# Attention in tiles of 128 queries: the value product and the mix of maps move between the first and second score bank

**Profiler page.** One profiled execution on the slowest core, in us unless ns is written; L12 is line 12 of the kernel. 1 busy time (PEld: TensorE's weight loads), 2 busy tenths in 40 slices (PEclk: granted clock), 3 DMA queues, 4 the chain that ended last, 5 costly groups with the idle time before them and its releaser, 6 DMA issues. The chain is left out here.

```text
span 6158.7 us, 86806 instructions
## 1 busy us (share of the span) xinstructions
PE 5368.3 (87%) x26015; PEld 4319.4 (70%) x26016; DVE 3376.4 (55%) x5696; ACT 2249.6 (37%) x3785; POOL 637.5 (10%) x680
## 2 busy tenths in 40 slices
PE   8899999678888869895999998999999889999980
PEld 4789988456666657684777876777777767877770
DVE  3452000267767754364565568565556685565565
ACT  5111111167767720132332345243334453333232
POOL 0000000012212000032000001010000010000005
PEclk9999999789999989897999999999999999999995
DMA  6212121256446233453464469474546795545458
GB/s 222 71 70 76 67 75 70 86 174 219 132 132 216 106 123 118 151 142 119 141 211 142 158 215 329 135 242 148 190 135 231 235 337 172 173 153 193 140 177 276
DMA packets 702730, 1001.54 MB, mean 163 GB/s; under 512 B 36544, under 2 KB 541485, under 8 KB 692563
## 3 DMA queue, kind: packets, MB, share of 16 engines
q1 hardware_dynamic: 639732, 750.95, 36.6%
q0 software_dynamic: 62816, 248.31, 12.7%
HBM read 763.14 MB, written 235.98 MB: 162 GB/s over the span
## 5 line engine op out<-in xcount | busy, mean ns | idle before, releaser
L1989 DVE TENSOR_TENSOR x_wl<-x_raw,x_wh 128x2048 fp32r<-128x2048 f32 x444 | 1009.1, 2288 | 300.6 <-ACT x_wh L1912 300.2
L2159 PE MATMUL x_psb<-x_wh,x_xh 128*128 128x512 f32 x2592 | 1044.2, 403 | 35.2 <-issue 22.9
L1912 ACT CAST x_wh<-x_raw 128x2048 fp32r<-128x2048 f32 x444 | 842.5, 1911 | 587.8 <-PE x_psb L2162 381.9
L2162 PE MATMUL x_psb<-x_wh,x_xl 128*128 128x512 f32 x2592 | 1022.6, 395 | 0.0
L2161 PE MATMUL x_psb<-x_wl,x_xh 128*128 128x512 f32 x2268 | 895.3, 395 | 0.0
L2159 PEld LDWEIGHTS x_psb<-x_wh,x_xh 128*128 128x128 f32 x2592 | 494.0, 191 | 146.7 <-issue 21.1
L2162 PEld LDWEIGHTS x_psb<-x_wh,x_xl 128*128 128x128 f32 x2592 | 493.4, 190 | 107.4
L2159 PE MATMUL x_psb<-x_wh,x_ah 128*128 128x512 f32 x1296 | 539.6, 416 | 20.7 <-DVE x_al L2015 16.8
L2162 PE MATMUL x_psb<-x_wh,x_al 128*128 128x512 f32 x1296 | 522.0, 403 | 0.0
L2161 PEld LDWEIGHTS x_psb<-x_wl,x_xh 128*128 128x128 f32 x2268 | 433.7, 191 | 85.5
L980 DVE TENSOR_REDUCE t_mx<-t_pss 128x1 f32<-128x512 f32 (+3 forms) x640 | 381.1, 609 | 197.1 <-PE t_pss L1036 108.8
(11 more groups left out here) (332 smaller groups left out, 8982.4 us busy)
## 6 DMA issues: line engine op xcount, KB each, us to landing
x_raw<-in_w_gate_up SPq DMA_DIRECT2D x592, 512.0 KB, 5.2
x_raw<-in_w_down SPq DMA_DIRECT2D x296, 512.0 KB, 5.0
y_d<-t_blank SPq DMA_DIRECT2D x8, 12288.0 KB, 47.8
y_d<-x_y SPq DMA_DIRECT2D x162, 256.0 KB, 2.4
x_brow<-in_b_gate_up POOLq DMA_DIRECT2D x37, 1024.0 KB, 5.9
zt_d<-j_z SPq DMA_DIRECT2D x144, 256.0 KB, 2.1
wm<-in_w_mod SPq DMA_DIRECT2D x24, 1024.0 KB, 5.7
j_raw<-in_w_in POOLq DMA_DIRECT2D x22, 1024.0 KB, 6.4
```

What stands on the lines that cost most here:

```text
L1912: nc.scalar.copy(wh[i % RAW][:, :, :], raw[:, i % RAW]).then_inc(whi, 1)
L1989: nc.vector.tensor_tensor(wl[i % RAW][:, :, :], raw[:, i % RAW], wh[i % RAW][:, :, :].bitcast(F32), ALU.subtract).then_inc(wlo, 1)
L2159: nc.tensor.matmul(out, still, wk, start=(k == 0), stop=False)
L2162: ins = nc.tensor.matmul(out, low[:, k, t], wk, start=False, stop=False)
```

**Old kernel.**

| what | before |
|---|---|
| time, median of 3 runs | 6143.18 us (6142.52 to 6146.22) |
| profiled execution, its own time | 6160.27 us |
| its span | 6158.7 us |
| attention stage, 1256 to 2170 us of the span: TensorE busy | 765.26 us of 914.00 |
| the same: VectorE busy | 666.83 us |
| the same: ScalarE busy | 654.28 us |
| mean granted TensorE clock there | 0.97 of full speed |
| ScalarE's copies (L939) waited for transposes (L1068) | 167.0 us, 226 times |
| ScalarE's exponentials (L917) waited for the negated maximum (L990) | 88.3 us, 139 times |
| weight loads of scores (L1032) waited for exponentials (L917) | 88.3 us, 114 times |
| score matmuls (L1032) waited for exponentials (L917) | 42.7 us, 58 times |
| score transposes (L1068, matmul) waited for the mix (L1011) | 76.0 us, 108 times |

**Computes.**

```python
def block(args):
    q_blk, i = args                       # 128 queries
    s = jnp.einsum('bnqd,bnkd->bnqk', q_blk, kt).astype(jnp.float32) * scale
    q_chunk = (i * Q_BLOCK + jnp.arange(Q_BLOCK)) // CHUNK
    mask = key_chunk[None, :] <= q_chunk[:, None]
    s = jnp.where(mask, s, -jnp.inf)
    p = jax.nn.softmax(s, axis=-1).reshape(B, DA_HEADS, 2, Q_BLOCK, S)
    a = p[:, :, 0] - lam * p[:, :, 1]
    return jnp.einsum('bhqk,bhkd->bhqd', a.astype(vt.dtype), vt)
...
o = rms_norm(o, g_sub) * (1.0 - lambda_init)
```

**Change tried.** The same instructions are issued by every engine; only the order of TensorE and VectorE within a step changes. TensorE writes bank 0 of the first map, then does the value product of the older tile, then the other banks of the first map. VectorE takes the maximum of bank 0 of the first map, then mixes the last tile, then takes the other maxima of the first map and those of the second. Tiles of one bank (i = 0 to 3) keep their order. ScalarE's program is not changed.

```diff
@@ VectorE
             def start(h, par, i):
-                for b in range(nb[i]):
-                    maximum(h, i, 0, b)
+                maximum(h, i, 0, 0)
...
             def both(last, this):
-                for q in range(4):
-                    if this and q < nb[this[2]]:
-                        maximum(this[0], this[2], 1, q)
+                if this:
+                    for s in range(2):
+                        for b in range(1 - s, nb[this[2]]):
+                            maximum(this[0], this[2], s, b)
@@ TensorE
             def start(h, par, i):
                 if i == 0:
                     pe.wait_ge(split, h * PIECES + PIECES)
-                for b in range(nb[i]):
-                    scores(h, par, i, 0, b)
+                scores(h, par, i, 0, 0)
...
             def both(last, this):
+                if this:
+                    for b in range(1, nb[this[2]]):
+                        scores(*this, 0, b)
                 for q in range(4):
                     if this and q < nb[this[2]]:
                         scores(*this, 1, q)
```

**Effect.** The kernel now needs 3.3% more time.

The changed kernel takes 6347.72 us (6345.82 to 6348.64, 4 runs) beside 6144.54 us for the kernel before: a ratio of 1.0332, with a 95% interval of 1.0319 to 1.0344. It is slower by some 203 us.

The account below looks back on a forecast made before the run. It took attention tiles to be bound by a loop between ScalarE and VectorE. 29.4 us per head times 8 heads gave 235 us, so 6143 + 235 = 6378 us; it predicted 6375 us, 8 times in 10 between 6310 and 6425.

Parts of the forecast that it names:

- Slower, by about 235 us: Attention stage, many-bank tiles: about 29.4 us more per head, 235 us over 8 heads; slower had chance 0.96.
- 3.9 us: Tile 15: ScalarE's exponentials start 3.9 us later, near 1706.4, behind the mix, three maxima, fold and sign.
- 1.2 us: Tile 15: ScalarE's copies find the first transposes done, giving back 1.2 us, so the tile loses about 2.7 us.
- The sum by tiles: Per head: four two-bank tiles at 2.2 us, four three-bank at 2.5, four four-bank at 2.65; together 29.4 us.
- The mis-sized term: Two-bank tiles: four per head, each 2.2 us longer.
- Tile 6 was priced at 2.3 to 2.5 us: Tile 6, two banks: mix (1.7 us), one maximum (0.6) and fold (0.4) nearly all come in front, 2.3 to 2.5 more.
- Nobody paid for the mix there: Tile 15 before: the mix ran under ScalarE's exponentials, costing only TensorE a short wait for the transposes.
- off the path: Tile 15: TensorE's own gain, its 1.00 us bank wait now filled by the value product, saves no time.
- The rival of the prediction: TensorE's order sets the pace, later maxima hidden, score-bank waits (42.7 and 88.3 us) vanish: about 6080 us; faster had chance 0.03.

**Why the prediction was right, and where a step of it was wrong.**

**The main cause.** VectorE's new order puts ScalarE's exponentials and copies into one loop with VectorE's mix and later maxima, so that the two wait for each other in turn. In the kernel before, ScalarE's exponentials of a tile's first map ran beside VectorE's mix of the last tile. In the changed one, VectorE starts the mix only when the last exponential of the last tile is done, then takes the maxima of banks 1 and on, and only then ScalarE may begin the first map. The number that shows it: 96 added copies of 1.05 us on ScalarE, behind the first map's exponentials of each many-bank tile, cost the changed kernel 96 to 105 us and the kernel before 6 us. ScalarE's wait for the negated maximum grew from 88.3 to 368.4 us with the change. No work was added at other places of ScalarE's program; that the second map's exponentials stand in the loop too rests on VectorE's wait for the last of them, 19.8 us before and 170.6 us after.

**Slower, by about 235 us: right in sign and in what ScalarE would wait for; it was 203 us.** The forecast was 6375 us, the time is 6347.72 us. It rested on ScalarE's start in each many-bank tile moving behind last exponential, mix, later maxima and fold. For tile 15 it had 3.9 us; ScalarE's idle time there grew from 1.50 to 5.12 us, by 3.6 us. What it took off again, 1.2 us because ScalarE's copies would find their transposes done, came in tile 15 too: their waits fell from 1.91 to 0.75 us. VectorE's new order alone, with TensorE's old one, took 6328.19 us, 181 us over the kernel before, so this is where nearly all of the loss comes in.

**The sum by tiles.** For tiles of four banks it had 10.6 us a head, measured 11.9 us; for three banks 10 us, measured 9.4 us; for two banks 8.8 us, measured 4.5 us. The mis-sized term is the one of two banks: it took hardly any time back there. In tile 5 ScalarE's copies had waited 1.23 us for the transposes and afterwards didn't wait at all, so that the step grew only from 4.87 to 5.59 us. Tile 6 was priced at 2.3 to 2.5 us. Its wait for the negated maximum did grow by that, from 0.25 to 2.58 us, but from the cast behind the first map's exponentials to the second map's exponentials ScalarE now took 1.94 us instead of 2.62 us. Its rows before,

```profile
1630.02 1.04 ACT L931 CAST t_qs<-t_rq 128x1024 fp32r<-128x1024 f32 x1
...
1632.64 0.69 ACT L917 ACTIVATE t_pr<-t_pss,t_negm 128x512 f32<-128x512 f32 x1
```

and after:

```profile
1700.71 0.69 ACT L917 ACTIVATE t_pr<-t_pss,t_negm 128x512 f32<-128x512 f32 x1 [2.58 <-DVE t_negm L990]
...
1701.94 1.04 ACT L931 CAST t_qs<-t_rq 128x1024 fp32r<-128x1024 f32 x1
1702.88 0.87 ACT L939 COPY t_at<-t_pst 128x512 f32<-128x512 f32 x2
...
1703.88 0.71 ACT L917 ACTIVATE t_pr<-t_pss,t_negm 128x512 f32<-128x512 f32 x1
```

So the step grew by 2.33 less 0.68, 1.65 us. The sum came out nearer than its terms, by luck: over eight heads the two-bank tiles were priced 34 us too high and the four-bank tiles 10 us too low. These rows also show that an instruction of ScalarE adds less than its duration: the copy starts 0.94 us after the cast of 1.04 us, an overlap of 0.10 us. The Trainium skill, "ScalarE: Activation LUTs", in the section "What ACT_TABLE_LOAD costs", has back-to-back ACTIVATEs overlap by about 93 ns; this cast and copy come near to it.

**"Nobody paid for the mix there" was wrong.** The prediction had the mix of the kernel before hidden under ScalarE's exponentials, but for a short wait of TensorE. With the mix cut to its first 128 keys, which leaves the rest of it out, the attention stage of the kernel before became 83.5 us shorter, that of the changed kernel 101.6 us. The mix was on the path already; that it was so by the transposes that waited for it and the second map's banks behind them is read from the order of the programs. So it isn't the mix, moved ahead of the maxima, that makes up the loss, as 183 us of it stay with the mix cut short in both; it is ScalarE's exponentials and copies, which had run beside it. The forecast came out near because it added up the wait of ScalarE itself, which holds both.

**TensorE's order "off the path": nearly right as part of the whole, wrong alone.** With VectorE's new order in place, TensorE's added about 20 us. But TensorE's order alone, with VectorE's old one, took 6415.06 us, 268 us over the kernel before: the value product, 3.39 us in tile 15, then stands in front of the banks whose maxima VectorE waits for (3.45 us), and the mix behind both. A part of that loss, how large was not measured, goes with a lower granted clock (0.85 in the stage). VectorE's new order, on top of that, gives 67 us back, as the mix is then done under the value product. The rival of the prediction, that the later maxima would be hidden and the waits for score banks vanish (6080 us), did not happen: those of the matmuls grew from 42.7 to 64.8 us, those of the weight loads only fell from 88.3 to 80.6 us.

**What to carry to other kernels.**

Before moving an instruction of one engine, ask for each other engine what it does in that stretch: an order is good when the long pieces of several engines (here exponentials, mix and value product) stand side by side, and one moved piece that waits for the end of another engine's work puts them one after the other. Idle time doesn't mean time to spare: ScalarE waited 368.4 us in the changed kernel and still the copies added to it were paid in full, because its waits were for an engine that was waiting for it. And two parts of a change must be tried apart and together: here they cost 181 us and 268 us alone, and 203 us together.

**What the runs showed of the hardware that was not expected.**

TensorE's granted clock fell with the change, and what that cost depended on where it fell. The same step (from the mix of tile 13 to that of tile 14) in two heads of the changed kernel; columns: us from the start of the span, length, busy time and instructions of PE, PEld, DVE, ACT and POOL, granted clock, DMA share, GB/s:

```profile
1493.76:1506.64 12.88, 10.75 (x74) 8.64 (x73) 8.12 (x16) 7.51 (x21) 0.00 (x0) 1.00 0.70 144
1779.63:1793.77 14.14, 11.85 (x60) 8.92 (x60) 8.20 (x17) 7.44 (x21) 0.00 (x0) 0.76 0.65 136
```

In the second, a score matmul that had waited 2.13 us (1.05 us in the first head) and the matmuls behind it run for some 5 us at the lower of the clock's two levels (1.2 instead of 2.4 GHz):

```profile
1784.63 0.80 PE L1032 MATMUL t_pss<-t_kh,t_qs 128*128 128x512 f32 x1 [2.13 <-ACT t_pr L917]
...
1786.36 0.78 PE L1032 MATMUL t_pss<-t_kh,t_qs 128*128 128x512 f32 x1
...
1789.48 0.78 PE L1032 MATMUL t_pss<-t_kh,t_qs 128*128 128x512 f32 x1
```

These take 0.78 to 0.80 us, 0.48 us in the first head, and the step is 1.26 us longer, as the transposes come later to ScalarE: its copies wait 1.84 us for them, 0.53 us in the first head. In the first head the low level had fallen on the value product ahead of the step, where it made nothing late enough to lengthen this step. The product, first that of the first head, then of the second:

```profile
1490.58 4.63 PE L1054 MATMUL t_pso<-t_v,t_at 128*128 128x128 f32 x26 [0.23 <-ACT t_ost L948]
...
1776.46 3.16 PE L1054 MATMUL t_pso<-t_v,t_at 128*128 128x128 f32 x26 [0.23 <-ACT t_ost L948]
```

The Trainium skill, "TensorE: Matmul & The Clock Gate", Part 1, says that the clock is set by how busy the engine has been recently, and lists a half and a full rate; the durations agree with the two rates. The clock over the stage was 0.97 before, 0.91 with VectorE's order alone, 0.89 with both and 0.85 with TensorE's alone. With VectorE's order alone a lower clock cost nothing that can be seen: the step from the mix of tile 9 to that of tile 10 took 10.21 us at 1.00 and at 0.79. What TensorE's order added to it, some 20 us, goes with the clock. Of the 96 many-bank steps of the changed kernel, the 45 with a granted clock of 0.95 or more are together 0.8 us longer than the same steps with VectorE's order alone, the 51 others together 18.2 us. No run held the clock fixed, so that the clock makes these 18 us is read from two traces and not shown by an experiment.
